# Local attention values by chunks of 64 queries in a fused four-layer encoder kernel

## The chip, the cores and the metric

One Trainium2 chip, all 8 NeuronCores, the same program on each. Core n holds prompt stream n and the sample streams 4n to 4n+3. There is no traffic between the cores. The metric is the device time of the slowest core, in microseconds (us); the figure for a kernel is the median of its runs.

## The reference, cut to what matters

Four layers. Each layer projects its input once, feeds three head groups, projects back, and ends in a SwiGLU block. The change touches the values of one head group, the sliding window over the prompt. Its keys and values come in chunks of 64 rows: a query chunk reads itself and the two chunks before it, whole chunks only.

```
CHUNK, WINDOW, N_HEADS, KV_HEADS, HEAD_DIM = 64, 128, 8, 2, 64
s = einsum(q, k) * HEAD_DIM ** -0.5        # over 3 chunks of keys: c-2, c-1, c
m = maximum(max(s), sink)
p = exp(s - m); p = p / (sum(p) + exp(sink - m))
o = einsum(p, v)                           # (64 queries, 4 heads of a group, 64)
...
h = x + concat([rms_norm(o), rms_norm(conv), rms_norm(mem_attention)]) @ w_out
y = h + (silu(gate) * up) @ w_down
```

Sample streams (one chunk of 64 each) read a cached window of 128 keys and themselves; both kinds also attend to 256 memory tokens.

## The kernel before

Activations lie transposed, features on the 128 partitions and tokens along the free dimension. A core's tokens form four groups of T = 576 columns: 512 prompt tokens and one sample chunk of 64. A step s is one group in one layer; the 16 steps are in `ORDER`: groups 0 and 1 alternate through the four layers, then groups 2 and 3. So steps 0, 2, 4 and 6 work on the first prompt tokens (g = 0), where the first block has no earlier keys.

In each step TensorE runs, in this order: attention(s), output projection, the input projection of step s+1, gate and up projection. Each engine has its own program in a fixed order, tied to the others by semaphores only. The down projection of step s-1 is cut into single matmuls (352 of 128x128 by 288 columns, a generator `down`) and used as filling between the attention's parts. `FILL = [16, 12, 28, 28, 28, 28, 28, 28, 48, 56]` says how many go where. Step 0 has no filling.

The attention has eight items, in `ITEMS`: w0, m0, w1, w2, w3, ws, m1, ms. w0 to w3 are blocks of 128 prompt queries (local attention), ws the sample's window, m0, m1, ms the memory attention. For item k TensorE issues scores(s, k+1), then values(s, k), then the filling. ScalarE's order in item k is: the exponentials of item k+1 (two halves h, one for each key and value head), then `weigh` of item k: copy the raw values out of PSUM (`a_lift`), logarithm of the denominators, exponential of the negative. VectorE's order is: `denominators` of item k (sum plus sink, PSUM to SBUF), then the additions to x that are due (`xadd`), the masks of item k+1, another chance for additions, `divide` of item k, another chance. How many additions are due follows from the count of filling matmuls issued so far (`done`).

A block of scores is laid out keys by queries, for two blocks of 128 keys (kd = 0 the earlier, kd = 1 its own), 4 heads times 128 queries = 512 columns each. Every query reads three of its four 64-key chunks, so two of the 64x64 corners must not count: `masks` writes zeros there with memsets on VectorE, and values(s, k) waits for them. Values are four matmuls of 512 columns over all 128 keys. `vones` puts a block of ones beside the values, so 64 partitions of the result are values and the other 64 are denominators; for h = 1 the two halves are swapped. Half h fills PSUM bank h of tensor ps[3] (two banks).

The filling's own PSUM tensor is ps[0], with two banks, one for each half si of the tokens. Output tile c, half si takes 22 matmuls, then `xadd` adds it to x on VectorE and so frees that bank. Tile n of the 16 is complete after 22(n+1) filling matmuls, and tile n+2 wants its bank:

```
if k == 0:
    bank((0, si))                       # TensorE waits for the addition two tiles back
...
free[0, si] = free[0] = v_x.at("dn", s, c, si)
```

Of the kernel before, what the change touches and what calls it, by code (L numbers as in the profile page):

```python
# [6 lines left out]
F32 = mybir.dt.float32  # L7
BF16 = mybir.dt.bfloat16
AF = mybir.ActivationFunctionType
# [17 lines left out]
XBUF = [[0, 1, 2, 3], [4, 5, 6, 7], [8, 9, 0, 1], [2, 3, 4, 5]]  # L27
ITEMS = ["w0", "m0", "w1", "w2", "w3", "ws", "m1", "ms"]
NI = len(ITEMS)
BEFORE = [next((t for t in range(s) if ORDER[t] == (ORDER[s][0] - 1, ORDER[s][1])), -1) for s in range(NS)]  # L30
MEMSTEP = {1: 1, 3: 2, 5: 3}

# [87 lines left out]
def build_program():  # L120
# [45 lines left out]
    with ExitStack() as es:  # L166
# [4 lines left out]
        def signal(name, by=1):  # L171
            return Signal(es.enter_context(nc.semaphore(name)), by)
# [40 lines left out]
              for i in range(2)]  # L213
# [13 lines left out]
        v_msk, v_car, v_ptl, v_cnv, v_mem, v_lift = [signal(n) for n in ("v_msk", "v_car", "v_ptl", "v_cnv", "v_mem", "v_lift")]  # L227
# [8 lines left out]
        stores = st_g + st_p + st_y + st_m + [st_d]  # L236
        signals = [mm_in, mm_hn, mm_sc, mm_pv, mm_ns, mm_out, mm_up, mm_dn, mm_mem, a_uq, a_sqh, a_ln, a_rs, a_v, a_sq, a_exp, a_dln,
                   a_den, a_silu, a_mem, a_sink, a_cb, a_lift, v_lift, v_set, v_uq, v_kf, v_kh, v_stg, v_add, v_sqs, v_xa, v_mx, v_x, v_act, v_pb, v_cb,
                   v_den, v_at, v_msk, v_car, v_ptl, v_cnv, v_mem, ld_g, ld_cv] + ld_w + ld_x + list(ld_c.values()) + ld_mvc + ld_m + stores
# [43 lines left out]
        def place_of(k, h=None):  # L283

            item, lo = ITEMS[k], slice(0, 128) if h is None else slice(64 * h, 64 * h + 64)
            if item == "ms":
                return pb[lo, :, TP:T]
            if item[0] == "m":
                return pb[lo, int(item[1]), 0:TP]
            return a_f[lo, :, TP:T] if item == "ws" else a_f[lo, :, 128 * int(item[1]):128 * int(item[1]) + 128]  # L290

        def raw_values(s, k, h):

            item = ITEMS[k]
            n = {"ms": 128, "ws": 256}.get(item, 512)
            v = ps[value_bank(s, k)][64 * h:64 * h + 64, 512 * h:512 * h + n]
# [19 lines left out]
        def tensor_program(e):  # L316
# [150 lines left out]
            def values(s, k):  # L467
# [3 lines left out]
                bank(u)  # L471
                pp = pT[2 * (k % 2):2 * (k % 2) + 2]
                for h in range(2):
                    w.wait_ge(*(v_msk.at(s, k, h) if item in ("w0", "w1", "w2", "w3") else a_exp.at(s, k, h)))
                if item == "ws":
                    w.wait_ge(*ld_c["vc"].at(s))
                    for h in range(2):
# [4 lines left out]
                elif item == "ms":  # L482
                    for i in range(4):
                        w.wait_ge(*ld_mvc[i].at(s))
                    for h in range(2):
                        for c in range(2):
                            for kt in range(2):
                                m = e.matmul(ps[u][:, 512 * h + 64 * c:512 * h + 64 * c + 64], vones(26 + 2 * kt + c, h),
                                             pp[h][:, 0, 128 * c + 64 * kt:128 * c + 64 * kt + 64], start=kt == 0, stop=kt == 1)
                        m.then_inc(*mm_pv.mark(s, k, h))  # L490
                elif item[0] == "m":
                    c = int(item[1])
                    w.wait_ge(*v_mem.at(l, "v1"))
                    for h in range(2):
                        for kt in range(2):
                            m = e.matmul(ps[u][:, 512 * h:512 * h + 512], vones(10 + 4 * l + 2 * kt + c, h), pp[h][:, kt, :], start=kt == 0,  # L496
                                         stop=kt == 1)
                        m.then_inc(*mm_pv.mark(s, k, h))
                else:
                    p = int(item[1])  # L500
                    w.wait_ge(*a_v.at(s))
                    k0 = 0 if 4 * g + p > 0 else 1
                    for h in range(2):
                        for kd in range(k0, 2):
                            vi = p if kd else p - 1 if p else 5 + l
                            m = e.matmul(ps[u][:, 512 * h:512 * h + 512], vones(vi, h), pp[h][:, kd, :], start=kd == k0, stop=kd == 1)  # L506
                        m.then_inc(*mm_pv.mark(s, k, h))
                free[u] = [a_dln.at(s, k), v_lift.at(s, k)] if item[0] == "m" else [v_den.at(s, k), a_lift.at(s, k)]

            def down(s):  # L510

# [152 lines left out]
        def scalar_program(e):  # L664
# [112 lines left out]
            def weigh(s, k):  # L777
# [152 lines left out]
        def vector_program(e):  # L930
# [174 lines left out]
            def masks(s, k):  # L1105

                g, l = ORDER[s]
                for h in range(2):
                    p = pT[2 * (k % 2) + h]
                    w.wait_ge(*a_exp.at(s, k, h))  # L1110
                    if k or g:
                        e.memset(p[0:64, 0, :].rearrange("p (a t) -> p a t", a=4)[:, :, 64:128].bitcast(F32), 0.0)
                    e.memset(p[64:128, 1, :].rearrange("p (a t) -> p a t", a=4)[:, :, 0:64].bitcast(F32), 0.0).then_inc(*v_msk.mark(s, k, h))

            def denominators(s, k):

                l = ORDER[s][1]
# [3 lines left out]
                        w.wait_ge(*st_m[i].at(MEMSTEP[s - 1] if s else 0))  # L1121
                w.wait_ge(*a_sink.at())
                for h in range(2):
                    w.wait_ge(*mm_pv.at(s, k, h))
                    m = e.tensor_tensor(out=den[k % 2][64 * h:64 * h + 64, 0:n].rearrange("p (a q) -> p a q", a=4),  # L1125
                                        in0=ps[value_bank(s, k)][64 - 64 * h:128 - 64 * h, 512 * h:512 * h + n].rearrange("p (a q) -> p a q", a=4),
                                        in1=esink[64 * h:64 * h + 64, 4 * l:4 * l + 4].unsqueeze(2).to_broadcast([64, 4, n // 4]), op=ALU.add)
                m.then_inc(*v_den.mark(s, k))

            def lift(s, k):  # L1130

# [5 lines left out]
            def divide(s, k):  # L1137
# [3 lines left out]
                o, d = place_of(k), den[k % 2][:, 0:n]  # L1141
                if item == "ms":
                    d = d.rearrange("p (c t) -> p c t", c=2)
                elif item[0] == "w":
                    d = d.rearrange("p (a t) -> p a t", a=4)
# [21 lines left out]
            def attention(s):  # L1167
# [12 lines left out]
                masks(s, 0)  # L1180
                for k in range(NI):
                    done = sum(FILL[:2 + k])
                    if ITEMS[k][0] == "w":
# [1 line left out]
                    else:  # L1185
                        lift(s, k)
                    xadds((done + 14) // 22)
                    if k + 1 < NI and ITEMS[k + 1] in ("w1", "w2", "w3"):
                        masks(s, k + 1)
# [443 lines left out]
```

## Time and profile before

| | us |
|---|---|
| median of 3 runs | 3088.12 |
| the three runs | 3087.96, 3088.12, 3627.21 |
| span of the profiled execution, slowest core (core 1) | 3100.5 |
| span, cores 0 to 3 | 3099.9 to 3100.5, granted clock 0.985 to 0.986 |
| span, cores 4 to 7 | 3083.9 to 3086.4, granted clock 0.990 to 0.991 |
| TensorE busy, core 1 | 3041.9 (98%) |
| VectorE busy | 1485.1 (48%) |
| ScalarE busy | 1393.6 (45%) |

For the profiled execution no time other than its spans is known. The clock is the share of full speed that TensorE was granted. A page of the profile gives averages over the span; the timeline gives single instructions with their start, and in brackets the idle time before them and what ended it.

### The profile page before, as it was taken

The page shows a single profiled execution, that of the slowest core. Times are in us where ns is not written, and L with a number is a line of the kernel's source. Part 1 is how long each engine was busy: PE and PEld are TensorE (multiplying, and loading weights), DVE is VectorE, ACT ScalarE, POOL GpSimd, SP SyncE. Part 2 cuts the span into 40 slices and gives each one's busy share as a digit, 9 for nine tenths or more (in the row PEclk, how much of TensorE's full clock was granted, in tenths as well). Part 3 has the DMA queues.
Part 4 walks back from the last instruction along what each step waited for, and adds up shares of the span by engine and source line. Part 5 has one row for each costly group of instructions (what it writes and reads, how often), then busy time and mean ns, then how long its engine had stood idle before and what let it go on. Part 6 is the DMA issues. An engine that isn't in the chain of part 4 may idle for free.

```text
span 3100.5 us, 65038 instructions; the slowest of 8 cores (3083.9 to 3100.5 us)
## 1 busy us (share of the span) xinstructions
PE 3041.9 (98%) x24610; PEld 2323.4 (75%) x24610; DVE 1485.1 (48%) x2573; ACT 1393.6 (45%) x2087; POOL 496.1 (16%) x908
## 2 busy tenths in 40 slices
PE   6799999999999999999999999999999999999999
PEld 4477777777777777777777777777777777777777
DVE  4635536265362744626355362553626446263431
ACT  5626436164551645426364362644516354362520
POOL 1111212111121211212111121111112112121111
PEclk9799999999999999999999999999999999999999
DMA  9497979879698796979979798796988969789786
GB/s 197 72 135 106 159 110 142 129 115 158 105 141 123 121 156 99 148 129 170 164 130 161 115 139 129 117 134 108 142 124 123 141 101 149 113 133 139 125 139 116
DMA packets 163309, 407.57 MB, mean 131 GB/s; under 512 B 48192, under 2 KB 56768, under 8 KB 163008
## 3 DMA queue, kind: packets, MB, share of 16 engines
q0 software_dynamic: 142464, 378.59, 81.1%
q1 hardware_dynamic: 20544, 24.82, 2.8%
q8 instruction: 207, 3.39, 0.4%
q14 instruction: 94, 0.77, 0.1%
HBM read 768.73 MB, written 14.20 MB: 253 GB/s over the span
## 4 chain that ended last, share of the span: by engine, by line
PE 97%; ACT 1%; DVE 1%; issue 1%; DMA 0%; SPq 0%; ACTq 0%; DVEq 0%
PE ps L337 66%; PE ps L522 22%; PE ps L506 2%; PE ps L347 2%; PE ps L378 1%; PE ps L435 1%; PE ps L496 1%; PE ps L461 1%; PE ps L479 0%; DMA x<-xT 0%; PE ps L402 0%; PE ps L395 0%; ACT pT L774 0%; DVE mx L935 0%; DVE xa L935 0%
## 5 line engine op out<-in xcount | busy, mean ns | idle before, releaser
L337 PE MATMUL ps<-mx,w 128*128 128x288 bf16 x13312 | 1658.4, 288 | 7.1 <-DVE mx L935 3.8
L337 PEld LDWEIGHTS ps<-mx,w 128*128 128x128 bf16 x13312 | 1307.2, 98 | 351.9 <-issue 15.3
L1334 DVE TENSOR_TENSOR act<-ps,rs 128x576 bf16<-128x576 f32 x352 | 266.6, 758 | 979.7 <-PE ps L337 954.0
L522 PE MATMUL ps<-act,w 128*128 128x288 bf16 x5632 | 719.3, 286 | 0.0
L881 ACT ACTIVATE rs<-ps 128x576 f32<-128x576 f32 x352 | 229.2, 651 | 1077.0 <-PE ps L337 1076.8
L522 PEld LDWEIGHTS ps<-act,w 128*128 128x128 bf16 x5632 | 549.2, 98 | 161.0 <-issue 6.5
L1386 POOL DMA_DIRECT2D w<-WA x536 | 285.5, 534 | 1730.6 <-PE ps L337 1353.8
L337 PE MATMUL ps<-xa,w 128*128 128x288 bf16 x3328 | 432.2, 288 | 1.0 <-DVE xa L935 1.0
L337 PEld LDWEIGHTS ps<-xa,w 128*128 128x128 bf16 x3328 | 326.3, 98 | 88.9 <-issue 2.6
L1386 POOL DMA_DIRECT2D w<-WD x256 | 135.3, 528 | 849.8 <-PE ps L337 433.8
L774 ACT ACTIVATE pT<-ps 128x1024 bf16<-128x1024 f32 (+1 forms) x192 | 182.4, 1002 | 34.3 <-PE ps L435 31.4
L681 ACT ACTIVATE rs<-ps 128x576 f32<-128x576 f32 x191 | 123.4, 646 | 134.4 <-PE ps L347 133.9
L1165 DVE TENSOR_TENSOR x<-ps,x 128x288 f32<-128x288 f32 x256 | 116.3, 455 | 120.8 <-PE ps L522 117.4
L692 ACT ACTIVATE uq<-ps 128x576 bf16<-128x576 f32 x128 | 82.5, 644 | 152.5 <-PE ps L337 152.5
L683 ACT ACTIVATE rs<-rs 128x576 f32<-128x576 f32 x191 | 130.5, 683 | 17.7
L935 DVE SCALAR_TENSOR_TENSOR uq<-uq,gtab_sb,rs 128x576 bf16<-128x576 bf16 x96 | 78.4, 817 | 108.1 <-ACT rs L683 108.0
L1264 DVE TENSOR_TENSOR x<-ps,x 128x576 f32<-128x576 f32 x120 | 90.1, 753 | 63.8 <-PE ps L337 63.0
L1125 DVE TENSOR_TENSOR den<-ps,esink 64x512 f32<-64x512 f32 (+1 forms) x160 | 101.6, 635 | 36.6 <-PE ps L506 33.1
L1149 DVE TENSOR_TENSOR a_f<-a_f,den 128x512 f32<-128x512 f32 (+1 forms) x80 | 51.1, 639 | 107.2 <-ACT den L798 107.2
L935 DVE SCALAR_TENSOR_TENSOR mx<-x,gtab_sb,rs 128x576 bf16<-128x576 f32 (+1 forms) x136 | 98.4, 776 | 6.0 <-ACT rs L899 5.6
L935 DVE SCALAR_TENSOR_TENSOR xa<-x,gtab_sb,rs 128x576 bf16<-128x576 f32 x128 | 98.1, 808 | 2.5 <-ACT rs L683 2.5
L792 ACT ACTIVATE a_f<-ps 64x512 f32<-64x512 f32 (+1 forms) x160 | 87.3, 546 | 1.3
(131 smaller groups left out, 1796.2 us busy)
## 6 DMA issues: line engine op xcount, KB each, us to landing
w<-WA POOLq DMA_DIRECT2D x536, 512.0 KB, 7.8
w<-WD POOLq DMA_DIRECT2D x256, 352.0 KB, 4.8
x<-xT SPq DMA_DIRECT2D x16, 576.0 KB, 9.3
yT<-x SPq DMA_DIRECT2D x15, 576.0 KB, 7.7
mkcTs<-mkcT POOLq DMA_DIRECT2D x16, 128.0 KB, 9.7
vall<-mvc POOLq DMA_DIRECT2D x64, 32.0 KB, 8.9
x<-memT SPq DMA_DIRECT2D x4, 256.0 KB, 10.2
o_mk<-den SPq DMA_DIRECT2D x8, 128.0 KB, 9.5
```

The source lines that it names most:

```text
L337: m = e.matmul(ps[u][:, 512 * b:512 * b + H], wv[:, kc, co:co + 128], src[:, kc, H * si:H * si + H], start=kc == 0, stop=kc == 7)
L522: m = e.matmul(ps[0][:, 512 * si:512 * si + H], wv[:, k % 11, :], act[:, k, H * si:H * si + H], start=k == 0, stop=k == NJ - 1)
L681: e.activation(out=halves(r[:]), in_=u2(u), func=AF.Ln, bias=EPS).then_inc(*a_ln.mark(*key))
L683: e.activation(out=r[:], in_=r[:], func=AF.Exp, scale=-0.5).then_inc(*a_rs.mark(*key))
L774: m = e.activation(out=p[:, k0:2, :], in_=u2(u, 512)[:, k0:2, :], func=AF.Exp, scale=0.125)
L881: e.activation(out=halves(r[:]), in_=u2(UPS[j % 2][0]), func=AF.Silu).then_inc(*a_silu.mark(s, j))
L935: e.scalar_tensor_tensor(out=out, in0=in_, scalar=col, in1=r, op0=ALU.mult, op1=ALU.mult).then_inc(sem, by)
L1125: m = e.tensor_tensor(out=den[k % 2][64 * h:64 * h + 64, 0:n].rearrange("p (a q) -> p a q", a=4), in0=ps[value_bank(s, k)][64 - 64 * h:128 ...
L1165: e.tensor_tensor(out=o, in0=ps[0][:, 512 * si:512 * si + H], in1=o, op=ALU.add).then_inc(*v_x.mark("dn", s, c, si))
L1264: e.tensor_tensor(out=o, in0=u2(TURN[c % 4]), in1=o, op=ALU.add).then_inc(*v_x.mark("out", s, c))
L1334: e.tensor_tensor(out=halves(act[:, j, :]), in0=u2(UPS[j % 2][1]), in1=halves(rs[rs_slot.get((s, "silu", j), 0)][:]), op=ALU.mult).then_in ...
L1386: e.dma_start(out=wb[n % NW][:, 0:src.shape[-1]], in_=src).then_inc(*ld_w[n % NW].mark(n))
```

## The change

The values of w0 to w3 are computed by query chunk c (0, 1) instead of by head. For each half h there are now four matmuls of 256 columns (4 heads times 64 queries): two that read only 64 key rows, as 64-row tiles (own block rows 0 to 63 for chunk 0; earlier block rows 64 to 127 for chunk 1), and two over all 128 rows (earlier block for chunk 0, own block for chunk 1). The 64-row ones of both h come first, right behind the scores of the next item, which are 64-row tiles too. The masked corners are never read, so `masks`, its signal and its memsets are gone.

The result lies by chunk: chunk c fills bank c, with both h in it. So ScalarE (`weigh`) and VectorE (`denominators`) both wait until h = 1 is complete, and then take turns: each starts its h = 1 instruction when the other has finished its h = 0 one. The signals `a_lift` and `v_den` are now raised for each h. The denominators lie in `den` by chunk, and `divide` reads them so. In a block without earlier keys only h times (one 64-row, one 128-row) matmuls remain.

```
 # values, TensorE
-                    k0 = 0 if 4 * g + p > 0 else 1
+                    older = p - 1 if p else 5 + l
+                    first = 4 * g + p == 0
+
+                    def seen(h, kd, c, rows, start, stop):
+
+                        return e.matmul(ps[u][:, 512 * c + 256 * h:512 * c + 256 * h + 256], vones(p if kd else older, h)[rows],
+                                        pp[h][rows, kd, :].rearrange("p (a c t) -> p c a t", a=4, c=2)[:, c], start=start, stop=stop,
+                                        tile_position=(rows.start, 0), skip_group_check=True)
+
                     for h in range(2):
-                        for kd in range(k0, 2):
-                            vi = p if kd else p - 1 if p else 5 + l
-                            m = e.matmul(ps[u][:, 512 * h:512 * h + 512], vones(vi, h), pp[h][:, kd, :], start=kd == k0, stop=kd == 1)
-                        m.then_inc(*mm_pv.mark(s, k, h))
+                        seen(h, 1, 0, slice(0, 64), h == 0, first)
+                        if not first:
+                            seen(h, 0, 1, slice(64, 128), h == 0, False)
+                    for h in range(2):
+                        if not first:
+                            seen(h, 0, 0, slice(0, 128), False, True)
+                        seen(h, 1, 1, slice(0, 128), first and h == 0, True).then_inc(*mm_pv.mark(s, k, h))
 # weigh, ScalarE
                     for h in range(2):
-                        w.wait_ge(*mm_pv.at(s, k, h))
-                        m = e.activation(out=place_of(k, h), in_=raw_values(s, k, h), func=AF.Copy)
-                    m.then_inc(*a_lift.mark(s, k))
-                    w.wait_ge(*v_den.at(s, k))
+                        w.wait_ge(*mm_pv.at(s, k, 1 if item in LOCAL else h))
+                        if h and item in LOCAL:
+                            w.wait_ge(*v_den.at(s, k, 0))
+                        m = e.activation(out=place_of(k, h), in_=raw_values(s, k, h), func=AF.Copy).then_inc(*a_lift.mark(s, k, h))
+                    w.wait_ge(*v_den.at(s, k, 1))
 # denominators, VectorE
                 for h in range(2):
-                    w.wait_ge(*mm_pv.at(s, k, h))
+                    w.wait_ge(*mm_pv.at(s, k, 1 if ITEMS[k] in LOCAL else h))
+                    if ITEMS[k] in LOCAL:
+                        if h:
+                            w.wait_ge(*a_lift.at(s, k, 0))
+                        m = e.tensor_tensor(out=den[k % 2][64 * h:64 * h + 64, :].rearrange("p (c a t) -> p c a t", c=2, a=4),
+                                            in0=local_bank(ps[value_bank(s, k)], h, slice(64 - 64 * h, 128 - 64 * h)),
+                                            in1=esink[64 * h:64 * h + 64, 4 * l:4 * l + 4].unsqueeze(1).unsqueeze(3).to_broadcast([64, 2, 4, 64]),
+                                            op=ALU.add).then_inc(*v_den.mark(s, k, h))
+                        continue
 # masks, VectorE: function and both calls removed
-                    if k or g:
-                        e.memset(p[0:64, 0, :].rearrange("p (a t) -> p a t", a=4)[:, :, 64:128].bitcast(F32), 0.0)
-                    e.memset(p[64:128, 1, :].rearrange("p (a t) -> p a t", a=4)[:, :, 0:64].bitcast(F32), 0.0).then_inc(*v_msk.mark(s, k, h))
```

## Rows read from the trace of the kernel before

**Rows 1.** The page of the slowest core, busy time of each engine.

```profile
PE 3041.9 (98%) x24610; PEld 2323.4 (75%) x24610; DVE 1485.1 (48%) x2573; ACT 1393.6 (45%) x2087; POOL 496.1 (16%) x908
```

**Rows 2.** The waits, TensorE alone: who waited for whom, us in total, times, longest.

```profile
PE ps L506 <- DVE pT L1113: 3.0, 3, 2.3
```

**Rows 3.** The timeline, TensorE alone, step 2, items w1 to ws: start, us.

```profile
454.66 0.61 PE L435 MATMUL ps<-uq,kh 64*128 64x512 bf16 x4
455.19 1.04 PE L506 MATMUL ps<-pT,vall 128*128 128x512 bf16 x4
456.07 3.59 PE L522 MATMUL ps<-act,w 128*128 128x288 bf16 x28
459.59 0.60 PE L435 MATMUL ps<-uq,kh 64*128 64x512 bf16 x4
...
464.53 0.28 PE L443 MATMUL ps<-uq,kcTs 64*128 64x256 bf16 x2
464.65 0.27 PE L443 MATMUL ps<-uq,kh 64*128 64x256 bf16 x2
...
469.79 0.61 PE L479 MATMUL ps<-pTs,vall 128*128 128x256 bf16 x4
470.24 3.59 PE L522 MATMUL ps<-act,w 128*128 128x288 bf16 x28
```

**Rows 4.** The timeline, all engines, item w0 of step 1 (a block with earlier keys).

```profile
254.87 1.02 PE L506 MATMUL ps<-pT,vall 128*128 128x512 bf16 x4
255.09 1.92 ACT L774 ACTIVATE pT<-ps 128x1024 bf16<-128x1024 f32 x2
255.57 1.39 DVE L1125 TENSOR_TENSOR den<-ps,esink 64x512 f32<-64x512 f32 x2 [1.16 <-PE ps L506]
255.73 3.59 PE L522 MATMUL ps<-act,w 128*128 128x288 bf16 x28
256.90 1.19 ACT L792 ACTIVATE a_f<-ps 64x512 f32<-64x512 f32 x2
256.99 0.46 DVE L1165 TENSOR_TENSOR x<-ps,x 128x288 f32<-128x288 f32 x1
...
258.83 0.63 ACT L798 ACTIVATE den<-den 128x512 f32<-128x512 f32 x1
259.57 0.69 DVE L1149 TENSOR_TENSOR a_f<-a_f,den 128x512 f32<-128x512 f32 x1 [1.15 <-ACT den L798]
```

**Rows 5.** The timeline, item w0 of step 2 (a block without earlier keys).

```profile
446.08 3.71 PE L522 MATMUL ps<-act,w 128*128 128x288 bf16 x28
...
447.55 0.46 DVE L1165 TENSOR_TENSOR x<-ps,x 128x288 f32<-128x288 f32 x1
447.63 1.19 ACT L792 ACTIVATE a_f<-ps 64x512 f32<-64x512 f32 x2
...
448.13 0.49 PEld L522 LDWEIGHTS ps<-act,w 128*128 128x128 bf16 x5 [0.23 <-issue]
```

**Rows 6.** The timeline, item w1 of step 3.

```profile
642.75 2.49 PE L522 MATMUL ps<-act,w 128*128 128x288 bf16 x19
643.87 1.19 ACT L792 ACTIVATE a_f<-ps 64x512 f32<-64x512 f32 x2
644.01 0.46 DVE L1165 TENSOR_TENSOR x<-ps,x 128x288 f32<-128x288 f32 x1
```

**Rows 7.** The timeline, step 0: the conv norm, then item w1's copies and logarithm.

```profile
71.84 0.65 ACT L681 ACTIVATE rs<-ps 128x576 f32<-128x576 f32 x1 [1.47 <-PE ps L347]
...
81.35 1.18 ACT L792 ACTIVATE a_f<-ps 64x512 f32<-64x512 f32 x2
...
82.56 0.63 ACT L795 ACTIVATE den<-den 128x512 f32<-128x512 f32 x1
```

**Rows 8.** The timeline, step 1: the exponentials of item m1, and its values.

```profile
279.50 1.94 ACT L774 ACTIVATE pT<-ps 128x1024 bf16<-128x1024 f32 x2
...
283.53 1.04 PE L496 MATMUL ps<-pT,vall 128*128 128x512 bf16 x4
```

More of the change, by code:

```diff
@@ L29 @@
 NI = len(ITEMS)
+LOCAL = ("w0", "w1", "w2", "w3")
 BEFORE = [next((t for t in range(s) if ORDER[t] == (ORDER[s][0] - 1, ORDER[s][1])), -1) for s in range(NS)]
@@ L226, in build_program @@
         v_act, v_pb, v_cb, v_den, v_at = signal("v_act"), signal("v_pb"), signal("v_cb"), signal("v_den"), signal("v_at")
-        v_msk, v_car, v_ptl, v_cnv, v_mem, v_lift = [signal(n) for n in ("v_msk", "v_car", "v_ptl", "v_cnv", "v_mem", "v_lift")]
+        v_car, v_ptl, v_cnv, v_mem, v_lift = [signal(n) for n in ("v_car", "v_ptl", "v_cnv", "v_mem", "v_lift")]
         ld_w = [signal("ld_w%d" % i, 16) for i in range(NW)]
@@ L238, in build_program @@
                    a_den, a_silu, a_mem, a_sink, a_cb, a_lift, v_lift, v_set, v_uq, v_kf, v_kh, v_stg, v_add, v_sqs, v_xa, v_mx, v_x, v_act, v_pb, v_cb,
-                   v_den, v_at, v_msk, v_car, v_ptl, v_cnv, v_mem, ld_g, ld_cv] + ld_w + ld_x + list(ld_c.values()) + ld_mvc + ld_m + stores
+                   v_den, v_at, v_car, v_ptl, v_cnv, v_mem, ld_g, ld_cv] + ld_w + ld_x + list(ld_c.values()) + ld_mvc + ld_m + stores
         squares4 = [sq[1], sq[0], xs[0], xs[1]]
@@ L289, in place_of, with local_bank @@
                 return pb[lo, int(item[1]), 0:TP]
-            return a_f[lo, :, TP:T] if item == "ws" else a_f[lo, :, 128 * int(item[1]):128 * int(item[1]) + 128]
+            if item == "ws":
+                return a_f[lo, :, TP:T]
+            p = 128 * int(item[1])
+            return a_f[lo, :, p:p + 128].rearrange("p a (c t) -> p c a t", c=2)
+        def local_bank(u, h, rows):
+            return u[rows, :].rearrange("p (c h a t) -> p h c a t", c=2, h=2, a=4)[:, h]
         def raw_values(s, k, h):
@@ L295, in raw_values @@
             n = {"ms": 128, "ws": 256}.get(item, 512)
+            if item in LOCAL:
+                return local_bank(ps[value_bank(s, k)], h, slice(64 * h, 64 * h + 64))
             v = ps[value_bank(s, k)][64 * h:64 * h + 64, 512 * h:512 * h + n]
@@ L473, in values @@
                 for h in range(2):
-                    w.wait_ge(*(v_msk.at(s, k, h) if item in ("w0", "w1", "w2", "w3") else a_exp.at(s, k, h)))
+                    w.wait_ge(*a_exp.at(s, k, h))
                 if item == "ws":
@@ L501, in values @@
                     w.wait_ge(*a_v.at(s))
-                    k0 = 0 if 4 * g + p > 0 else 1
-                    for h in range(2):
-                        for kd in range(k0, 2):
-                            vi = p if kd else p - 1 if p else 5 + l
-                            m = e.matmul(ps[u][:, 512 * h:512 * h + 512], vones(vi, h), pp[h][:, kd, :], start=kd == k0, stop=kd == 1)
-                        m.then_inc(*mm_pv.mark(s, k, h))
-                free[u] = [a_dln.at(s, k), v_lift.at(s, k)] if item[0] == "m" else [v_den.at(s, k), a_lift.at(s, k)]
+                    older = p - 1 if p else 5 + l
[4 more added lines that the diff above has]
+                                        tile_position=(rows.start, 0), skip_group_check=True)
+                    for h in range(2):
+                        seen(h, 1, 0, slice(0, 64), h == 0, first)
[5 more added lines that the diff above has]
+                        seen(h, 1, 1, slice(0, 128), first and h == 0, True).then_inc(*mm_pv.mark(s, k, h))
+                free[u] = [a_dln.at(s, k), v_lift.at(s, k)] if item[0] == "m" else [v_den.at(s, k, 1), a_lift.at(s, k, 1)]
             def down(s):
@@ L1103, in memory @@
                         *v_mem.mark(l, "v%d" % kt))
[L1105 to L1110, printed above, removed]
-                    if k or g:
-                        e.memset(p[0:64, 0, :].rearrange("p (a t) -> p a t", a=4)[:, :, 64:128].bitcast(F32), 0.0)
-                    e.memset(p[64:128, 1, :].rearrange("p (a t) -> p a t", a=4)[:, :, 0:64].bitcast(F32), 0.0).then_inc(*v_msk.mark(s, k, h))
             def denominators(s, k):
@@ L1143, in divide @@
                     d = d.rearrange("p (c t) -> p c t", c=2)
+                elif item == "ws":
+                    d = d.rearrange("p (a t) -> p a t", a=4)
                 elif item[0] == "w":
-                    d = d.rearrange("p (a t) -> p a t", a=4)
+                    d = d.rearrange("p (c a t) -> p c a t", c=2, a=4)
                 if item[0] == "m":
@@ L1179, in attention @@
                 fold(sq[1], 0, s, "conv")
-                masks(s, 0)
                 for k in range(NI):
@@ L1187, in attention @@
                     xadds((done + 14) // 22)
-                    if k + 1 < NI and ITEMS[k + 1] in ("w1", "w2", "w3"):
-                        masks(s, k + 1)
                     xadds((done + 20) // 22)
```

4 lines of the change are left out of this document (2 added, 2 removed).

## The prediction

> **What bounds the kernel now.** I read the spans of the cores, then the page, TensorE's waits, and last the timeline of single attention items, because the change moves fractions of a microsecond 60 times over. TensorE is busy 98% of the span, the others half of it or less [rows 1]. On TensorE the four value matmuls of the local items waited for the masks only three times, 3.0 us together, and all of that is in step 0 or close to it [rows 2]. So from step 1 on a microsecond less on TensorE is a microsecond off the span, and work taken from VectorE alone is worth nothing. The reader should also see what a busy TensorE hides: matmuls are modelled as pipelined, so a short wait inside the filling shows only as a stretch that is too long, or as a gap in the weight loads.
>
> **The matmuls.** A normal local item takes from 455.19 to 456.07, 0.88 us, for four matmuls of 512 columns [rows 3]. In its place come two pairs of 64-row tiles and four whole matmuls, each of 256 columns. The whole ones have a twin in the sample's values: 4 times 256 columns, from 469.79 to 470.24, 0.45 us [rows 3]. The pairs have a twin in the sample's scores, which alternate between row tiles 0 and 64 with 256 columns: the second pair starts 0.12 us after the first (464.53, 464.65) [rows 3]. Two pairs are then 0.24, or 0.21 if their columns alone count. The switch between tile shapes costs about 0.10 us: the scores take 0.53 us (454.66 to 455.19) where two pairs of 512 columns are 0.43 at the 2.4 GHz granted here, level 1.00 of the clock [rows 3]. It is paid once before and once after, since the halves stand behind scores of their own shape. So 0.88 becomes about 0.68: 0.20 us saved for each block with earlier keys. A block without them has 2 times 256 columns on one row tile, which can't pair, and 2 times 256 whole: the same 1024 columns as before, nothing saved. Of the 64 local items 4 are in step 0 and 3 are such blocks in steps 2, 4 and 6. The other 57 give 57 x 0.20 = 11.4 us. Bounds for an item: 0.21 saved at best; if the halves don't run in pairs they cost 4 x 0.107 = 0.43 and nothing is saved.
>
> **The masks.** Their memsets run on VectorE and in steps 1 to 15 nobody waits for them [rows 2]. Worth nothing there; step 0 is below.
>
> **The turns of ScalarE and VectorE.** This is the term that decides. Take w0 of step 1 [rows 4]. Before, VectorE made both denominators at once, 255.57 to 256.96, and the first addition to x followed at 256.99 to 257.45. That addition frees the bank for output tile 2 of the filling. Tile 2 starts with filling matmul number 44 counted from 0, and w0's filling starts at 28, so 16 matmuls into it. A filling matmul takes (459.59 - 456.07 - 0.10) / 28 = 0.122 us [rows 3], so TensorE wants the bank at 255.73 + 1.95 = 257.68. The addition was 0.2 us early.
>
> After, VectorE's h = 1 denominator waits for ScalarE's h = 0 copy, and ScalarE issues that copy behind the two exponentials of m0, at 256.90 [rows 4]. What made those late is not touched: ScalarE has its norm of the conv group and the exponentials of w0 and m0 back to back. The copy ends half of 1.19 later, 257.49. ScalarE to VectorE takes 0.11 (exponential over at 258.83 + 0.63 = 259.46, division at 259.57) [rows 4]. Then the denominator, 0.69 (half of 1.39), from 257.60 to 258.29; 0.03 later the addition, 0.46, to 258.78; and 0.13 to TensorE (below): 258.91. TensorE would want the bank at 257.68 - 0.20 = 257.48. It stops for 1.43 us. Queued behind VectorE's waiting instruction are exactly this addition, the next one and the division; behind TensorE's wait is the rest of the filling.
>
> Step 2 has the same in a block without earlier keys, and shows that this addition is already at the edge [rows 5]: it ends at 448.01, the weight loads pause 0.23 us and go on at 448.13, and the 28 matmuls take 3.71 us instead of 3.59. That is a stop of some 0.11, and a delay of about 0.13 from the addition to the matmul. Bank wanted at 446.08 + 1.95 = 448.03, had at about 448.14. After: copy 447.63 + 0.59 = 448.22, + 0.11 + 0.69 + 0.03 + 0.46 + 0.13 = 449.63. That is 1.49 us more than before.
>
> In w1 the same chain just misses. Step 3 stands for the 15 [rows 6]: the addition of tile 3 must free its bank for matmul 110, 26 into the filling that starts at 84. Wanted after the change: 642.75 - 0.20 + 26 x 0.122 = 645.72. Had: 643.87 + 0.59 + 0.11 + 0.69 + 0.03 + 0.46 + 0.13 = 645.88, so 0.16 late. If a delay is 0.05 shorter for each engine, it is nothing. In w2 and w3 the addition waits for TensorE's tile in any case, and its own bank is wanted over 2 us after that, so VectorE's later start is hidden.
>
> ScalarE's logarithm waits for the h = 1 denominator: 0.11 + 0.69 + 0.11 after its h = 0 copy instead of 0.60, 0.3 us later in each local item. The cover for it is the time between exponentials and values: for m1 they end at 279.50 + 1.94 = 281.44 and the values start at 283.53 [rows 8], 2.1 us. After three local items it has lost 0.9 of ScalarE's delay and 0.6 of TensorE's gain: 0.6 is left, so nothing stops. Were the cover gone, each local item would cost up to 0.3 + 0.2 = 0.5 us.
>
> **Step 0** has no filling, and ScalarE paces it. The conv norm there started 1.47 us late, because its sums stood behind w0's values, which stood behind the masks [rows 2, 7]. Without masks ScalarE gains up to 1.47. The turns give back 0.3 in each of four items: in w1 the copies start at 81.35, the logarithm at 82.56 [rows 7]; it would be 81.35 + 0.59 + 0.11 + 0.69 + 0.11 = 82.85. Sum -0.3 us, bounds -1.5 and +1.2.
>
> **Shapes of the two copies.** The denominators and the copies keep 512 columns and 64 partitions, but now read two PSUM banks and write in runs of 64. No row has that form. Nearest are the present ones, 0.69 and 0.59, which I take; 0.1 more for each adds 0.2 to each stop, 3 us in all, and 0.05 less takes 1.5 off.
>
> **The sum.** Steps with earlier keys throughout (12): +1.43 + 0.16 - 4 x 0.20 = +0.79, together +9.5. Steps 2, 4, 6: +1.49 + 0.16 - 3 x 0.20 = +1.05, together +3.2. Step 0: -0.3. Total +12.4 us on the profiled execution: 3100.5 to 3112.9. Its span is of the die with the lower clock, 12.4 above the median of the runs, 3088.1; the items are equally regular on the other die, so the same difference goes on the median: 3100.5 us, 0.4% slower.
>
> The Trainium skill has a rule that speaks against this change (TensorEngine Tiling (Array Packing), section PSUM Bottleneck): packing the array speeds up TensorE but not the emptying of PSUM, which may become the bottleneck. The shares of the page alone, 48% and 45% for the engines that empty it, speak against that rule [rows 1]; the addition in w0, already at the edge [rows 5], speaks for it. Without the rule the sum would be the first rival's, with it mine.
>
> **Rivals.**
> 1. *The turns cost nothing on TensorE* (not slower). It decides at the point where w0's addition is through before matmul 44, which needs ScalarE's first copy 1.4 us sooner than the rows have it, or VectorE not stuck behind it. For it: in 12 of 15 steps this addition was early before, by 0.2 us as in [rows 4]. Against: every engine runs in program order, and step 2's gap. It gives -11.4 - 0.3: 3076 us.
> 2. *The halves don't overlap* (the change doesn't do what it says): weight loads of the same row tile, or reads in runs of 64, keep them apart. Nothing is saved, but the stops stay, shorter where the filling starts 0.20 later (12 in w0, 15 of 0.16 in w1): 12.4 + 11.4 - 12 x 0.20 - 15 x 0.16 = +19: 3107 us. Against: the sample's scores pair at 0.12.
> 3. *Half of it*: the delays are shorter than I take them and w1 is on time, or ScalarE's queue in w0 moves up a little. +1.1 instead of 1.43 in w0 and 0 in w1: 12.4 - 15 x 0.49, +5: 3093 us.
>
> **How the numbers follow.** Forecast 3100.5 (chance 0.62, with its own range 3096 to 3106), rival 3 0.15, rival 2 0.10, rival 1 0.10, something else 0.03. The range reaches to rivals 2 and 3 and takes in 3 us for the shapes: 3090 to 3110. The 3076 of rival 1 stays outside. A measurement here can tell about 2% (62 us) from no change, and no case comes near it: within 2% 0.97, faster 0.01, slower 0.02.
>
> **What would show it.** In the timeline after: local values about 0.68 us to the start of the filling; w0's filling of 28 matmuls over 4.8 us instead of 3.59, with a gap in the weight loads behind the 16th; VectorE's two denominators apart, the second right behind ScalarE's first copy, and the addition at once behind it; ScalarE's logarithm 0.3 us later. Wrong it would be if w0's addition still starts within 0.3 us of the old place, or if a pair of halves starts more than 0.2 us behind the other.

## The result, and the profile after

The changed kernel takes 3112.4 us against 3088.0 us, a ratio of 1.0079 (95% interval 1.0063 to 1.0095): 24.4 us slower, where +12.4 was forecast. Slower was right, the size was half of what came, and 3112.4 lies outside the range of 3090 to 3110. The ratios and times in this document leave out runs in which the cores of a die were disturbed. A ratio is taken from the means of the runs, against runs of the kernel before that were made beside them (median 3087.3 us for the experiments), so it need not be the quotient of two times given here.

TensorE's busy time fell as expected and its span grew. From the page of the slowest core (core 2), to be held against [rows 1]:

```profile
span 3110.8 us, 65030 instructions; the slowest of 8 cores (3105.8 to 3110.8 us)
...
PE 3020.6 (97%) x24858; PEld 2325.0 (75%) x24858; DVE 1442.9 (46%) x2325; ACT 1392.6 (45%) x2087; POOL 496.2 (16%) x908
```

TensorE's waits (us in total, times, longest) name a line that [rows 2]'s view did not have at all:

```profile
PE ps L357 <- DVE sqs L965: 29.1, 6, 17.0
PE ps L543 <- DVE x L1187: 26.0, 31, 1.4
```

The filling waited 31 times for additions to x, about twice in each step with filling: once for 1.3 us or so, once for 0.4. The first is the forecast one, the second is not. Item w0 of step 1, all engines, in answer to [rows 4] (start, us; in brackets the idle time before and what ended it):

```profile
250.73 0.61 PE L471 MATMUL ps<-uq,mkh 64*128 64x512 bf16 x4
251.17 0.93 PE L517 MATMUL ps<-pT,vall 64*128 64x256 bf16 x8
251.56 1.92 ACT L795 ACTIVATE pT<-ps 128x1024 bf16<-128x1024 f32 x2
251.93 2.12 PE L543 MATMUL ps<-act,w 128*128 128x288 bf16 x16
252.20 0.69 DVE L1140 TENSOR_TENSOR den<-ps,esink 64x512 f32<-64x512 f32 x1 [4.13 <-PE ps L517]
253.37 1.20 ACT L815 ACTIVATE a_f<-ps 64x512 f32<-64x512 f32 x2
254.05 0.69 DVE L1140 TENSOR_TENSOR den<-ps,esink 64x512 f32<-64x512 f32 x1 [1.15 <-ACT a_f L815]
254.76 0.82 DVE L1187 TENSOR_TENSOR x<-ps,x 128x288 f32<-128x288 f32 x2
254.83 0.63 ACT L817 ACTIVATE den<-den 128x512 f32<-128x512 f32 x1 [0.27 <-DVE den L1140]
255.37 1.63 PE L543 MATMUL ps<-act,w 128*128 128x288 bf16 x12 [1.31 <-DVE x L1187]
256.93 0.11 PEld L445 LDWEIGHTS ps<-uq,kh 64*128 64x128 bf16 x4 [0.24 <-issue]
```

The second denominator stands behind ScalarE's first copy (idle 1.15), the addition behind that, and the filling stops after its 16th matmul for 1.31 us. Every link is where the prediction has it. The matmuls too: from the first score to the filling is 251.93 - 250.73 = 1.20 us, where a local item had 1.41 before (454.66 to 456.07, [rows 3]) and 1.21 was forecast.

The loss that was not forecast lies in the tail. In step 1 of the kernel before, from the division of ws to the values of ms, it ran like this:

```profile
283.14 0.42 DVE L1149 TENSOR_TENSOR a_f<-a_f,den 128x256 f32<-128x256 f32 x1 [1.49 <-ACT den L798]
283.30 0.29 PE L452 MATMUL ps<-uq,mkcTs 64*128 64x64 bf16 x8
283.49 1.54 DVE L935 SCALAR_TENSOR_TENSOR mx<-yb,gtab_sb,rs 128x576 bf16<-128x576 f32 x2
...
284.40 6.04 PE L522 MATMUL ps<-act,w 128*128 128x288 bf16 x48
...
284.94 1.38 DVE L1134 COPY pb<-ps 64x512 f32<-64x512 f32 x2
...
286.36 0.46 DVE L1165 TENSOR_TENSOR x<-ps,x 128x288 f32<-128x288 f32 x1
...
289.00 0.76 DVE L943 TENSOR_TENSOR sqs<-sq 128x576 bf16<-128x576 f32 x1 [0.27 <-ACT sq L686]
...
290.28 0.65 PE L347 MATMUL ps<-sqs,ones 128*128 128x288 bf16 x4
290.77 0.40 PE L488 MATMUL ps<-pT,vall 128*128 128x64 bf16 x8
```

and in step 1 of the changed kernel like this:

```profile
280.78 0.29 PE L462 MATMUL ps<-uq,mkcTs 64*128 64x64 bf16 x8
...
281.54 0.43 DVE L1171 TENSOR_TENSOR a_f<-a_f,den 128x256 f32<-128x256 f32 x1 [1.48 <-ACT den L820]
281.88 3.10 PE L543 MATMUL ps<-act,w 128*128 128x288 bf16 x24
281.88 1.54 DVE L957 SCALAR_TENSOR_TENSOR mx<-yb,gtab_sb,rs 128x576 bf16<-128x576 f32 x2
...
283.34 1.38 DVE L1154 COPY pb<-ps 64x512 f32<-64x512 f32 x2
...
284.75 0.46 DVE L1187 TENSOR_TENSOR x<-ps,x 128x288 f32<-128x288 f32 x1
...
285.36 3.10 PE L543 MATMUL ps<-act,w 128*128 128x288 bf16 x24 [0.38 <-DVE x L1187]
...
287.39 0.76 DVE L965 TENSOR_TENSOR sqs<-sq 128x576 bf16<-128x576 f32 x1 [0.36 <-ACT sq L707]
...
288.30 0.65 PE L357 MATMUL ps<-sqs,ones 128*128 128x288 bf16 x4
...
289.11 0.39 PE L498 MATMUL ps<-pT,vall 128*128 128x64 bf16 x8 [0.15 <-issue]
```

Hold the division of ws against the start of TensorE's scores of ms: 0.16 before them in the one, 0.76 after them in the other. ScalarE and VectorE are 0.92 us late relative to TensorE. The chain behind that division (scale the conv rows, copy m1's raw values, add tile 8 to x) therefore ends late, and filling matmul 220 waits. The values of ms stand behind the second pair of sums, which needs the squares of the local outputs folded (`sqs<-sq`, the second of them); they start 0.81 us after the first sum instead of 0.49.

To add this up I use one measure in all kernels: the distance on TensorE from the start of one landmark to the next, in steps with earlier keys (typical step; before is read on core 5, whose clock of 0.991 is that of the kernels below). The landmarks are the scores of m0, w1, w2, w3, ws, m1, ms, then the sums of the local outputs and the sums of the memory outputs. A column carries the name of the item whose filling it holds. The column ms moves by up to 0.1 us either way from step to step where it is above 7.6, the others hardly at all but for a step or two:

```
                        w0    m0    w1    w2    w3    ws    m1    ms     sum
before                 5.00  4.94  4.94  4.94  4.72  4.51  6.98  7.58  43.61
the changed kernel     6.20  4.94  4.88  4.73  4.52  4.51  7.52  7.94  45.24
add_in_gap_w0          4.73  4.94  4.88  4.73  4.52  4.51  7.52  7.92  43.75
turns_alone            6.20  4.94  4.94  4.94  4.72  4.51  7.11  7.89  45.25
add_in_gap_and_m1      4.73  4.94  4.88  4.73  4.52  4.51  6.98  8.48  43.77
bank_per_head_2        4.76  5.06  4.73  4.73  4.53  4.51  7.01  7.88  43.21
bank_per_head_3        5.22  5.06  4.73  4.73  4.53  4.51  7.02  7.86  43.66
gap_squares_later      4.73  4.94  4.88  4.73  4.52  4.51  6.98  7.59  42.88
gap_all_squares_later  4.73  4.94  4.73  4.73  4.52  4.51  6.98  7.58  42.72
```

The changed kernel: w0 +1.20, w1 -0.06, w2 and w3 -0.41 together, tail (m1 and ms) +0.90. In the last step the tail is 6.98 and 7.58 as before; there ScalarE has no squares of a next step's x to make. The sum: 12 x (1.20 - 0.47) + 3 x (1.47 - 0.47) for steps 2, 4 and 6 (w0 4.63 to 6.10) + 14 x 0.90 - 0.35 in step 0 (42.95 to 42.60) = 8.8 + 3.0 + 12.6 - 0.4 = +24.0, against +24.4 measured.

### The profile page after: what moved, and what is told of

Its sections match the earlier page's. It is cut to its first block, busy times and chain, and to the rows that moved or that the text cites. A ratio compares the mean times of both kernels' runs of the same rounds, so it can differ in the third digit from the quotient of the medians.

```text
span 3110.8 us, 65030 instructions; the slowest of 8 cores (3105.8 to 3110.8 us)
## 1 busy us (share of the span) xinstructions
PE 3020.6 (97%) x24858; PEld 2325.0 (75%) x24858; DVE 1442.9 (46%) x2325; ACT 1392.6 (45%) x2087; POOL 496.2 (16%) x908
## 4 chain that ended last, share of the span: by engine, by line
PE 92%; ACT 3%; DVE 2%; issue 2%; DMA 0%; DVEq 0%; ACTq 0%; SPq 0%
PE ps L347 66%; PE ps L543 19%; PE ps L357 2%; ACT pT L795 1%; PE ps L388 1%; PE ps L517 1%; PE ps L445 1%; PE ps L506 1%; DVE mx L957 1%; DVE pb L1154 1%; ACT L795 0%; DVE x L1187 0%; ACT a_f L815 0%; ACT rs L702 0%; PE ps L471 0%
## 5 line engine op out<-in xcount | busy, mean ns | idle before, releaser
L1140 DVE TENSOR_TENSOR den<-ps,esink 64x512 f32<-64x512 f32 x128 | 88.2, 689 | 156.8 <-ACT a_f L815 79.7
## 6 DMA issues: line engine op xcount, KB each, us to landing
x<-xT SPq DMA_DIRECT2D x16, 576.0 KB, 11.4
mkcTs<-mkcT POOLq DMA_DIRECT2D x16, 128.0 KB, 11.4
```

The source lines that it names most:

```text
L1140: m = e.tensor_tensor(out=den[k % 2][64 * h:64 * h + 64, :].rearrange("p (c a t) -> p c a t", c=2, a=4), in0=local_bank(ps[value_bank(s, k ...
```

## The experiments

**add_in_gap_w0.** Does w0's stop come from the addition's place in VectorE's queue?

```
-            def denominators(s, k):
+            def denominators(s, k, between):
                         if h:
+                            between()
                             w.wait_ge(*a_lift.at(s, k, 0))
...
-                        denominators(s, k)
+                        denominators(s, k, lambda: xadds((done + 4) // 22) if k == 0 else None)
```

> The changed kernel, with one edit: in w0 the addition to x that is due runs on VectorE between its two denominators, in the time in which it waits for ScalarE's copy. Theory A (the larger part of the loss is w0's addition queued behind VectorE's wait): w0, from the scores of m0 to the scores of w1, falls from 6.20 us to about 4.8 in 15 steps, 21 us; what ScalarE's late logarithms cost in m1's filling and after it (0.5 and 0.35 us a step in the changed kernel) stays or grows a little, since TensorE is earlier. Time 3112 - 21 + 0 to 6 = 3091 to 3097. Rival (TensorE waits in w0 for something else, as ScalarE's copies or a bank of the scores): w0 stays within 0.3 us of 6.20 and the time within 5 us of 3112.

Measured 3088.8 us, ratio 1.0005 (0.9995 to 1.0015), so 23.6 us less than the changed kernel. w0 is 4.73. In step 3 the addition stands in the gap, and the filling runs through:

```profile
630.57 3.59 PE L543 MATMUL ps<-act,w 128*128 128x288 bf16 x28
630.84 0.69 DVE L1141 TENSOR_TENSOR den<-ps,esink 64x512 f32<-64x512 f32 x1 [4.13 <-PE ps L517]
631.56 0.46 DVE L1188 TENSOR_TENSOR x<-ps,x 128x288 f32<-128x288 f32 x1
632.00 1.20 ACT L815 ACTIVATE a_f<-ps 64x512 f32<-64x512 f32 x2
632.68 0.68 DVE L1141 TENSOR_TENSOR den<-ps,esink 64x512 f32<-64x512 f32 x1 [0.66 <-ACT a_f L815]
```

Theory A holds; the stop is worth 15 x about 1.5 us. The tail did not change (7.52 and 7.92), and it alone takes the matmuls' gain away: the kernel is as fast as the one before.

**turns_alone.** What do the turns cost without the new matmuls?

```
 # the kernel before; weigh on ScalarE
-                        w.wait_ge(*mm_pv.at(s, k, h))
+                        w.wait_ge(*mm_pv.at(s, k, 1 if item in LOCAL else h))
+                        if h and item in LOCAL:
+                            w.wait_ge(*v_den.at(s, k, 0))
 # denominators on VectorE
-                    w.wait_ge(*mm_pv.at(s, k, h))
+                    w.wait_ge(*mm_pv.at(s, k, 1 if ITEMS[k] in LOCAL else h))
+                    if h and ITEMS[k] in LOCAL:
+                        w.wait_ge(*a_lift.at(s, k, 0))
```

> The kernel before, its matmuls of 512 columns and its masks, with only the turns of ScalarE and VectorE added in w0 to w3 (both wait for h = 1 of the values, and each waits for the other's h = 0 instruction). It computes what the kernel before computes. Theory A (turns cost w0 1.4 us, w1 0.2 to 0.3, and the later logarithms make the additions and sums in m1 and ms late): +1.4 in w0 and, since TensorE is not 0.6 us earlier as in the changed kernel, about 0.3 of the 0.9 us in the tail: 15 x 1.9 = +28 us, 3116. Rival B (the tail's loss comes from TensorE running ahead of ScalarE, not from the turns): +1.4 in w0 and nothing in the tail: 15 x 1.5 = +22, 3110. Rival C (the loss is in the new matmuls and their layout, not in the turns): within 5 us of 3088.

Measured 3115.0 us, ratio 1.0091 (1.0069 to 1.0112), from two runs: +27.7 us, about what theory A has. w0 takes 6.20, exactly as in the changed kernel, so w0's matmul gain is swallowed whole by a longer stop. The tail loses 0.13 + 0.31 = 0.44 here, half of the 0.90, where theory A had 0.3 and rival B nothing. The stretches from step 1 on give 25 us of the total (w0 +1.20 where theory A took 1.4), and step 0 gives 1.0 (42.95 to 43.94). In step 3 TensorE stops 1.05 us in w0, and ScalarE's logarithm waits 0.26 for the second denominator:

```profile
637.19 1.20 ACT L795 ACTIVATE a_f<-ps 64x512 f32<-64x512 f32 x2
637.87 0.68 DVE L1129 TENSOR_TENSOR den<-ps,esink 64x512 f32<-64x512 f32 x1 [0.89 <-ACT a_f L795]
638.59 0.82 DVE L1169 TENSOR_TENSOR x<-ps,x 128x288 f32<-128x288 f32 x2
638.65 0.63 ACT L797 ACTIVATE den<-den 128x512 f32<-128x512 f32 x1 [0.26 <-DVE den L1129]
639.19 1.63 PE L523 MATMUL ps<-act,w 128*128 128x288 bf16 x12 [1.05 <-DVE x L1169]
```

**masks_left_out.** The kernel before, with `masks`, its calls and its signal removed. The masked corners then count in the output.

```
-                    w.wait_ge(*(v_msk.at(s, k, h) if item in ("w0", "w1", "w2", "w3") else a_exp.at(s, k, h)))
+                    w.wait_ge(*a_exp.at(s, k, h))
```

> The kernel before without the masks: the memsets and their signal are left out, so the two masked corners count in the output, and the values wait for the exponentials alone. Theory A: nobody waits for the memsets from step 1 on, step 0 gains up to 1.5 us: 3086.5 to 3088. Rival (the memsets' place on VectorE delays additions or divisions that TensorE needs): 5 us or more off.

Measured 3085.1 us, ratio 0.9995 (0.9984 to 1.0005). Step 0 is 1.40 shorter (41.55), nothing else moves by more than 0.06 us. The interval holds 1, so the total gain itself is not shown; the 1.4 in step 0 is what the trace has.

**bank_per_head_2.** The new matmuls without the turns: half h has bank h to itself again, ScalarE and VectorE read different partitions of it. The 64-row tiles of one half then write the same bank from both row tiles, so the kernel orders them by a wait of TensorE on its own signal `mm_half`. (An earlier form, bank_per_head, put the two pairs between the scores with nothing to order them; it gave no time.)

```
-                        return e.matmul(ps[u][:, 512 * c + 256 * h:512 * c + 256 * h + 256], ...
+                        return e.matmul(ps[u][:, 512 * h + 256 * c:512 * h + 256 * c + 256], ...
 # first_halves: h0 rows 0-63 (bank 0), h1 rows 64-127 (bank 1), each raising mm_half
+                    if ITEMS[k] in LOCAL:
+                        first_halves(s, k)
                     if k + 1 < NI:
                         scores(s, k + 1)
                     values(s, k)
 # values
+                    if not first:
+                        w.wait_ge(*mm_half.at(s, k, 1))
+                    seen(s, k, 1, 1, 0, slice(0, 64), first, first)
+                    if not first:
+                        seen(s, k, 0, 0, 1, slice(64, 128), False, False)
 # weigh and denominators: the waits of the turns removed
```

> The changed kernel's eight matmuls without the turns: half h fills bank h, as in the kernel before, and ScalarE and VectorE read as they did there. The halves h0 rows 0-63 and h1 rows 64-127 go ahead of the next item's scores, the other two behind them, with a wait of TensorE on its own signal between, because they swap banks. Theory A (matmuls save 0.20 us in 57 items, all the loss is from the turns): w0 about 4.8, w1 to w3 about 4.73 us, the tail after ms's scores 0 to 0.25 us a step longer than before, since TensorE runs up to 0.8 us ahead: 3088 - 11.4 - 1.5 + 0 to 3.5 = 3075 to 3079. Rival (half or more of the tail's 0.9 us comes from TensorE running ahead): tail +0.5 us and more, 3083 to 3088. The wait on its own signal could cost up to 0.1 us an item, 6 us more for each.

Measured 3090.8 us, ratio 1.0025 (0.9995 to 1.0054; one of its five runs was 24 us above the others and lifts the ratio): a miss of 12 us against theory A. Inside the items it does as expected: w0 4.76, the tail +0.33 instead of +0.90 (m0's 5.06 holds w1's first halves, which stand ahead of the landmark). The miss lies ahead of w0. The first halves want the bank that the conv norm still holds, and m0's scores now queue behind them. Step 1:

```profile
251.14 0.28 PE L484 MATMUL ps<-pT,vall 64*128 64x256 bf16 x2 [0.55 <-ACT rs L720]
...
251.26 0.61 PE L472 MATMUL ps<-uq,mkh 64*128 64x512 bf16 x4
```

From the last 12 filling matmuls ahead of them to the scores are 2.30 us (248.96 to 251.26); before it was 1.56 (252.70 to 254.26). In steps 2, 4 and 6 it is 0.11 us more, so 12 x 0.74 + 3 x 0.11 = 9.2 us of the 12 are there. This was my edit's fault and says nothing about the change.

**bank_per_head_3.** The same with w0's first halves behind the scores.

```
-                    if ITEMS[k] in LOCAL:
+                    if ITEMS[k] in LOCAL and k:
                         first_halves(s, k)
                     if k + 1 < NI:
                         scores(s, k + 1)
+                    if k == 0:
+                        first_halves(s, k)
```

> bank_per_head_2, but in w0 both pairs of halves stand behind the scores of m0, so the scores no longer wait for the bank that the conv norm holds (6.7 us in 12 steps in the trace of bank_per_head_2, and 0.12 us more). There TensorE's wait on its own signal is exposed, by an estimate of 0.2 us. Theory A (matmuls -11.4; what bank_per_head_2 lost again is this wait and 0.3 us of tail a step from TensorE's lead): about 3088 - 12 + 15 x 0.2 + 14 x 0.3 = 3083, 3081 to 3085. Rival (something else of the new order costs it): 3088 or more.

Measured 3086.4 us, ratio 0.9999 (0.9988 to 1.0009): better by 4.4, but short of the 3081 to 3085 expected. w0 is 5.22, not about 5.0. In step 3 the two pairs of halves in w0, with TensorE's wait on its own signal between them, start 0.45 us apart:

```profile
628.79 0.27 PE L484 MATMUL ps<-pT,vall 64*128 64x256 bf16 x2
629.21 0.58 PEld L484 LDWEIGHTS ps<-pT,vall 64*128 64x128 bf16 x6 [0.37 <-issue]
629.24 0.83 PE L484 MATMUL ps<-pT,vall 64*128 64x256 bf16 x6 [0.18 <-PE ps L484]
```

**add_in_gap_and_m1.** Is the late addition in m1 the bound of the tail, or only where it shows first?

```
                     else:
+                        if k == NI - 2:
+                            xadds((done + 4) // 22)
                         lift(s, k)
```

> add_in_gap_w0 with one more edit: in m1 the addition to x that is due runs on VectorE ahead of its two copies of the raw values instead of behind them. Theory A (what limits the tail is ScalarE's chain, late by its logarithms; the late addition is only where TensorE notices first): m1's filling falls from 7.52 to about 7.0 us, but the sums of the local outputs' squares come no earlier, so TensorE waits the same time there: within 2 us of add_in_gap_w0. Rival (the addition itself is the bound): 14 x 0.5 = 7 us faster than add_in_gap_w0, 3081 to 3083.

Measured 3089.2 us, ratio 1.0006 (0.9991 to 1.0021), the same as add_in_gap_w0. The stretch m1 is back at 6.98, and ms has grown from 7.92 to 8.48: the 0.54 us turned into a wait at the sums. Step 3:

```profile
661.83 0.76 DVE L965 TENSOR_TENSOR sqs<-sq 128x576 bf16<-128x576 f32 x1 [0.28 <-ACT sq L707]
662.21 0.93 PE L357 MATMUL ps<-sqs,ones 128*128 128x288 bf16 x4
...
663.50 0.39 PE L498 MATMUL ps<-pT,vall 128*128 128x64 bf16 x8 [0.35 <-issue]
```

The four sums, which took 0.65, now take 0.93, because the second pair waits for the fold behind ScalarE's squares. ScalarE's chain is the bound, the addition was a symptom.

**gap_squares_later, with its control before_squares_later.** If ScalarE is the bound, one instruction less ahead of the tail must cure it. Edit of the first against add_in_gap_w0, and of the second against the kernel before:

```
-XSQUARE = (3, 5)
+XSQUARE = (5, 6)
```

> add_in_gap_w0 with one more edit: ScalarE squares the next step's x (two instructions of 1.15 us) in ws and m1 instead of in w2 and ws, so up to the squares of the local outputs it has one less to do. The turns and the logarithms' wait stay. Theory A (the tail's loss is ScalarE's lateness of about 0.9 us, whatever caused it): m1's filling is back at 6.98 and the stretch after it at 7.58 us, 14 x 0.9 = 12.6 us less than add_in_gap_w0: 3076 to 3078. Rival (it is VectorE's queue or the sums' banks): nothing, 3088 to 3090.

> The kernel before, with only ScalarE's two squares of the next step's x moved from w2 and ws to ws and m1. A control for gap_squares_later. Theory A (the tail of the kernel before has no wait on ScalarE, so the move is worth something only where the turns or TensorE's lead made ScalarE late): within 1.5 us of the kernel before, 3087 to 3089. Rival (the move is a gain of its own): 3 us or more faster.

The first measured 3077.0 us, ratio 0.9966 (0.9950 to 0.9982). The tail is 6.98 and 7.59, cured, with turns and late logarithms still in it. The control measured 3087.0 us, ratio 1.0022 (0.9989 to 1.0055; one of its runs was 36 us above the others), and its typical step is that of the kernel before in every stretch, to 0.01 us. In step 0, which has no filling, the move gives 1.1 us in both (42.95 to 41.86 in the control, 42.60 to 41.54 in the other). From step 1 on it is worth nothing by itself, and 12 us where ScalarE had become late.

**head_squares_later.** The same move in bank_per_head_2.

> bank_per_head_2 with the same move of the squares of x as in gap_squares_later. Theory A: its tail has little left to lose, so 0 to 3.5 us less than bank_per_head_2: 3074 to 3077. Rival (TensorE's lead costs the tail 0.5 us or more there): 7 to 10 us less than it.

Measured 3084.3 us, ratio 0.9990 (0.9977 to 1.0002): 6.5 us less than bank_per_head_2, with the tail at 6.98 and 7.58. That is twice theory A's bound and just short of the rival's 7 to 10. Of it 14 x 0.33 = 4.6 is the tail, and 1.0 is step 0 (41.52 to 40.48), as in the control.

**gap_all_squares_later.** The best version: gap_squares_later with `if k == 0` removed, so that the additions that are due stand between the denominators in all local items.

> gap_squares_later with the additions that are due run between the two denominators in all of w0 to w3. Theory A (what is left of the turns is w1's late addition, 0.15 us a step against 4.73 in w2): w1 falls from 4.88 to 4.73, 15 x 0.15 = 2.3 us: 3074 to 3076. Rival (an addition in the gap whose tile is not complete yet holds back the h = 1 denominator and the logarithm, and the tail gets late): no gain, 3077 or more.

Measured 3072.5 us, ratio 0.9952 (0.9936 to 0.9969), 15 us faster than the kernel before and 40 faster than the changed one. w1 is 4.73, like w2, and the filling's waits for additions no longer stand among TensorE's longest:

```profile
PE ps L357 <- DVE sqs L965: 27.7, 6, 16.4
PE ps L445 <- ACT pT L795: 4.9, 3, 3.2
PE ps L347 <- DVE mx L957: 3.5, 3, 1.8
```

Against gap_squares_later it is 4.5 us, where the shorter w1 gives 2.3.

## Why the prediction was right and wrong

**The matmuls**: right. 0.20 us for each block was forecast, 0.20 to 0.21 came (w2 4.94 to 4.73). The pairs run at the pace of the sample's scores (the second 0.11 us behind the first) and no switch of shape was added. Rival 2 is out. So 57 items gave 11.4 to 12 us on TensorE, and in gap_all_squares_later the stretches from step 1 on are 12.8 us shorter together than before.

**The stop in w0**: right in place, mechanism and size. 1.43 forecast, 1.31 in the trace's own count, +1.20 for the stretch (forecast 1.43 - 0.20 = 1.23); in steps without earlier keys +1.47 (1.49). add_in_gap_w0 shows that the addition's place in the queue is the whole cause. That rules out rival 1; rival 3 would have had w0 at +0.90 and w1 at -0.20.

**w1**: right. -0.06 for the stretch, forecast 0.16 - 0.20 = -0.04. **Masks and step 0**: right, -1.4 from masks alone and -0.35 with the turns; -1.5 at most and -0.3 were forecast. All these terms together came to 8.8 + 3.0 - 0.4 = +11.4 us, where the forecast's sum of them was +12.4.

**The later logarithms**: this step failed; its price was nothing, and it cost 12.6 us. The prediction took 0.3 us of delay and 0.2 us of TensorE's gain for each of three local items, 1.5 us in all, held that against a cover of 2.1 us, and said "0.6 is left, so nothing stops". Both the lateness and the cover were wrong.

The lateness came to 0.9, not 1.5. The delay of one item is right (0.27 us idle in the trace). But until the exponentials of w3 ScalarE still stands idle for TensorE's scores, in both kernels, and so what it lost earlier is gone. Its exponentials of w3 before, then of w3 and m1 after, step 1:

```profile
269.84 1.94 ACT L774 ACTIVATE pT<-ps 128x1024 bf16<-128x1024 f32 x2 [0.27 <-PE ps L435]
```

```profile
267.73 1.94 ACT L795 ACTIVATE pT<-ps 128x1024 bf16<-128x1024 f32 x2 [0.24 <-PE ps L445]
...
277.89 1.94 ACT L795 ACTIVATE pT<-ps 128x1024 bf16<-128x1024 f32 x2
```

The scores of w3 start at 269.13 before and at 267.02 after, so the exponentials end 2.65 us behind them in both. For m1 (scores at 278.79 and 276.27) it is 2.65 us before [rows 8] and 3.56 after: 0.91 late. Between lie the weighing of w2 and of w3, and 2 x (0.27 + 0.20) is 0.94. The squares of the next step's x, also in that stretch, leave ScalarE no idle time to catch up in; in the last step, which has none, the tail loses nothing.

The cover was measured in one place only, from m1's exponentials to its values. Nothing stops there, that is true: 1.17 us are left (279.83 to 281.00). But ScalarE's output reaches TensorE by two other ways in the tail, with less cover, and neither was priced. One goes over VectorE's queue: logarithm and exponential of ws, its division, two conv scales, m1's copies, the addition that frees the bank. In the rows of before above, that addition ends at 286.36 + 0.46 = 286.82, and 0.13 later TensorE may go on; it wants the bank at 284.40 + 24 x 0.122 = 287.33. That is 0.38 us of cover, and 0.92 - 0.38 = 0.54 is just what the stretch m1 grew by (6.98 to 7.52).

The other goes over the squares of the local outputs and their fold to the values of ms. The sums themselves are not late, the four take 0.65 us in both kernels. The values behind them are: in each of the nine traces looked at they start 0.91 to 1.08 us after the end of the second fold (here 289.11 - 288.15 = 0.96), also in add_in_gap_and_m1, where that fold ends 0.4 us behind the first sum. Before it was already 1.01 (290.77 - 289.76), with the values close behind the sums, so this way had at most 0.1 us of cover. The fold ends 6.46 us after the start of ms's scores before and 7.37 after, 0.91 later, and the tail loses 0.90. What the 0.9 to 1.1 us between fold and values consist of is not shown; the profile puts the idle time at their end down to "issue". In gap_squares_later the fold is back at 6.46, and the loss is gone. 14 x 0.90 = 12.6 us, and with the +11.4 above this is the +24.0 that the stretches give.

Both halves of the lateness count: with the turns alone the fold is 0.50 late and the tail loses 0.44 a step (turns_alone), with TensorE's lead alone 0.40 and 0.33 (bank_per_head_2), with the two together 0.91 and 0.90. The latenesses add up; the losses add to a little more than their sum, because the first part of each is spent on the cover.

The rule weighed in the prediction (the Trainium skill, TensorEngine Tiling (Array Packing), section PSUM Bottleneck) says that with a packed array the emptying of PSUM may become the bottleneck. The trace agrees so far as TensorE now waits for the engines that empty it (31 times, 26.0 us). But turns_alone loses 27.7 us with the value matmuls of the kernel before, so most of the loss comes from the order of the two engines, and not from a faster TensorE. The shares of busy time show none of it: ScalarE and VectorE are busy 45% and 46% of the span, and yet in each step their output reaches TensorE once with 0.4 us and once with at most 0.1 us to spare.

Left open: gap_all_squares_later gains 4.5 us on gap_squares_later, and the stretches of its steps give 2.5. In the profiled executions the median of the cores' spans falls by 3.0 us and the slowest core's by 4.5, and the cores of one execution differ by up to 4 us, so the other 2 us are not shown to come from the edit. No kernel with the matmuls alone and no other cost was found; bank_per_head_3 still pays for its own wait.

## What to carry to other kernels

When two engines take turns, list everything queued behind the waiting instruction, and put what is ready into the gap: one moved addition was worth 24 us here. When a delay is small but repeats in a row of items, start counting at the last place where the late engine still stands idle for the bound one. Then don't test its cover at one consumer; follow the late engine's output along every path back to the bound engine, and take the smallest slack. And a gain on the bound engine uses up the same slack as a delay on the others, so both are charged to one account.

## What the runs showed of the hardware

TensorE's wait on its own matmuls' signal, with nothing between, spread two pairs of 64-row tiles from 0.11 us apart (the changed kernel) to 0.45 (bank_per_head_3). The values of ms, behind a wait for VectorE's fold and two sums, started 0.91 to 1.08 us after the fold's end in nine traces. ScalarE's and VectorE's instructions kept their times with the strided layout over two banks: 0.69 us for a denominator, 0.60 for a copy, as before.
